# Feed-forward block: token groups and token tiles accumulated side by side in several PSUM banks

## Chip, cores and metric

One core of one Trainium2 chip runs the whole program in a single launch. The metric is the device time of that launch in microseconds (us). Five engines are named below: PE (TensorE; its weight loads stand in the profile as PEld), ACT (ScalarE), DVE (VectorE), POOL (GpSimd) and SP (SyncE, which issues the transfers).

## What is computed

The reference is one inference layer: a combined projection, three branches (sparse attention, a gated linear recurrence, cross-attention), a gated merge, an output projection, and a feed-forward block. The change touches the feed-forward block alone:

```python
u = jax.nn.relu(rms_norm(x, lp['pre_ffn_gain']) @ lp['w_up'])
return x + rms_norm((u * u) @ lp['w_down'], lp['post_ffn_gain'])
```

D_MODEL is 1024, the hidden width 4096. The 1024 prompt tokens and 64 sample tokens go through it together, as 1088 tokens.

## The kernel before

Every float32 product is made from a high and a low part in a 4-byte matmul type: for each slice of 128 along the contraction there are three matmuls, high by high, high by low and low by high, accumulated in one PSUM bank (`three_products`, L195 to L201, where L199 issues the matmul). PSUM has eight banks of 128 x 512.

`block_ffn` (L1827) walks the hidden width in 8 groups of 512 features (N_GRP). Weights come in slabs of 128 x 2048 through a ring of two slots; SP loads a slab, ACT rounds it to the high part (L1924), POOL subtracts to get the low part (L1900) and raises `w_split`. A hidden group takes four slabs: two of w_up, then two of w_down.

**Up.** For each of 4 feature tiles f of 128 and each of three token groups (384, 384 and 320 tokens, `GROUPS`) there is one unit: 8 slices of the contraction, 24 matmuls with the weights stationary and the tokens moving. `ups` holds the 12 units in the order f, then token group. Unit u uses bank u % 4 (B_UP = 4) and waits for `up_free`, the count of relus done. `up_free`, `u_ready` and `acc_done` are set ahead by LEAD, LEAD and 18 at the block's start. ACT takes a finished unit out of PSUM with a relu (L1933) and squares it to the high part u_hi (L1935); DVE squares the same relu in float32 (L1967) and subtracts u_hi to get u_lo (L1971), which raises `u_ready`.

**Down.** For each half of the 1024 output columns and each of 9 token tiles there is one unit: 4 slices of the contraction, 12 matmuls with the tokens' u stationary and 512 columns of w_down moving. The 18 units use banks 4 to 6 in turn (B_DN = 3). PE waits for `u_ready` before the tiles 0, 3 and 6 of the first half (L2019), that is for units 9, 10 and 11 of `ups` in turn. DVE adds a finished bank to the sum `acc` in SBUF (L1977) and raises `acc_done`. Before the first group DVE clears `acc` with 18 memsets (L1961), each of which raises `acc_done` by one.

In the last group DVE also does the closing norm: after the add of down unit d (d above 9) it runs `last_norm` of tile d - 10 (L1985, L1989), for which ACT has squared the tile (L1953) and POOL raised it to the power -0.5 (L1912, L1914). The results leave by transfers from SP (L1888).

PE's order is the program's: up units 0 to 11, then down units 0 to 17, for each group in a loop.

Of the kernel before, what the change touches and what calls it, by code (L numbers as in the profile page):

```python
# [7 lines left out]
P = 128  # L8
# [12 lines left out]
N_TILE = T_PAD // P  # L21
TILE_P = SEQ // P
KT = D_MODEL // P
GROUPS = [(0, 384), (384, 384), (768, T_ALL - 768)]
# [20 lines left out]
ALU, ACT, AX = mybir.AluOpType, mybir.ActivationFunctionType, mybir.AxisListType  # L45
# [28 lines left out]
def rows(i):  # L74
    return P if i < TILE_P else DEC
# [19 lines left out]
def build(nc, io):  # L95
    with ExitStack() as ctx:
# [36 lines left out]
        with ExitStack() as last:  # L133
            weight_ring(g, last, "w2")

            g.big = last.enter_context(nc.sbuf_tensor("big", [P, N_TILE * D_MODEL], F32))
            g.merged = g.big[:, 0:KT * T_ALL].rearrange("p (k t) -> p k t", k=KT)
            block_gate_merge(g)
            g.h_at = -(-nc.sbuf_base // 64) * 64
            g.h_hi = last.enter_context(nc.sbuf_tensor("f_hi", [P, KT, T_PAD], F32R))  # L140
            g.h_lo = last.enter_context(nc.sbuf_tensor("f_lo", [P, KT, T_PAD], F32R))
            block_out(g)
            block_ffn(g)
# [46 lines left out]
def slab_view(g, n, k, cols):  # L190
    s = n % 2
    return [w[:, s, 0:k * cols].rearrange("p (k c) -> p k c", k=k) for w in (g.w_hi, g.w_lo)]


def three_products(pe, out, left, right, k):  # L195

    for kk in range(k):
        for n, (a, b) in enumerate(((0, 0), (0, 1), (1, 0))):
            last = pe.matmul(out, left(a, kk), right(b, kk),  # L199
                             start=(kk == 0 and n == 0), stop=(kk == k - 1 and n == 2))  # L200
    return last  # L201
# [1622 lines left out]
FK = FF_G // P  # L1824


def block_ffn(g):  # L1827
    nc, io = g.nc, g.io
    n0 = g.slab
# [5 lines left out]
    ups = [(f, c0, n) for f in range(FK) for c0, n in GROUPS]  # L1835
    downs = [(half, i) for half in range(2) for i in range(N_TILE)]
    NU, ND = len(ups), len(downs)
    B_UP, B_DN = 4, 3
    LEAD = 4
    with ExitStack() as ctx:  # L1840
        sb = lambda name, shape, dt=F32: ctx.enter_context(nc.sbuf_tensor("ff_" + name, shape, dt))
# [15 lines left out]
        with nc.Block() as block:  # L1857
            @block.sync
            def _(sp):
                def load(i, s):  # L1860

                    n, slot = n0 + 4 * i + s, s % 2
                    sp.wait_ge(g.w_split, n - 1)
                    if s < 2:
                        src = w_up[:, bass.ds(i * FF_G + s * 256, 256)].rearrange("(k p) c -> p k c", p=P)
                        k = KT
                    else:
                        src = w_down[bass.ds(i * FF_G, FF_G), (s - 2) * 512:(s - 1) * 512].rearrange(
                            "(k p) c -> p k c", p=P)
                        k = FK  # L1870
                    sp.dma_start(g.w_raw[:, slot, :].rearrange("p (k c) -> p k c", k=k), src
                                 ).then_inc(g.w_loaded[slot], 16)


                with sp.Fori(0, N_GRP - 1) as i:
                    load(i, 2)
                    load(i, 3)
                    load(i + 1, 0)
                    load(i + 1, 1)
                load(N_GRP - 1, 2)  # L1880
                load(N_GRP - 1, 3)
                sp.wait_ge(up_full, N_GRP * NU)
                sp.dma_start(gain[:], io["post_ffn_gain"][0].partition_broadcast(P)).then_inc(gain_in, 16)
                for t in range(N_TILE):
                    sp.dma_start(x2[0:rows(t), t, :], g.d_x2[row_slice(t), :]).then_inc(g.arrived[t], 16)
                for t in range(N_TILE):
                    sp.wait_ge(y_done, t + 1)
                    sp.dma_start(outs[t], acc[0:rows(t), t, :]).then_inc(y_out, 16)  # L1888
                sp.wait_ge(y_out, 16 * N_TILE)
# [65 lines left out]
            @block.vector  # L1955
            def _(dve):
                V = nc.vector
                V.memset(sq[:, 0, 0:1], 0.0).then_inc(u_ready, LEAD)
                V.memset(sq[:, 0, 1:2], 0.0).then_inc(up_free, LEAD)
                for half, t in downs:  # L1960
                    V.memset(acc[:, t, half * 512:(half + 1) * 512], 0.0).then_inc(acc_done, 1)  # L1961
                dve.wait_ge(acc_done, ND)

                def group(i, after_down):
                    for u, (f, c0, n) in enumerate(ups):
                        dve.wait_ge(up_free, i * NU + u + 1 + LEAD)
                        V.tensor_tensor(sq[:, u % 2, 0:n], relu[:, u % 2, 0:n], relu[:, u % 2, 0:n],  # L1967
                                        ALU.mult).then_inc(sq_made, 1)
                        dve.wait_ge(sq_made, i * NU + u + 1)
                        dve.wait_ge(squared, i * NU + u + 1)  # L1970
                        V.tensor_tensor(u_lo[:, f, c0:c0 + n], sq[:, u % 2, 0:n], u_hi[:, f, c0:c0 + n].bitcast(F32),  # L1971
                                        ALU.subtract).then_inc(u_ready, 1)
                    for d, (half, t) in enumerate(downs):
                        dst = acc[:, t, half * 512:(half + 1) * 512]
                        dve.wait_ge(dn_full, i * ND + d + 1)
                        dve.wait_ge(acc_done, i * ND + d + 1)
                        V.tensor_tensor(dst, dst, g.ps[:, 4 + d % B_DN, :], ALU.add).then_inc(acc_done, 1)  # L1977
                        after_down(d)

                def last_norm(t):  # L1980

                    r = rows(t)
                    a = acc[0:r, t, :]
                    dve.wait_ge(roots, 2 * t + 2)
                    V.scalar_tensor_tensor(out=a, in0=a, scalar=ss[0:r, t:t + 1], in1=gain[0:r, :],  # L1985
                                           op0=ALU.mult, op1=ALU.mult).then_inc(normed, 1)
                    dve.wait_ge(normed, t + 1)
                    dve.wait_ge(g.arrived[t], 32)
                    V.tensor_tensor(a, a, x2[0:r, t, :], ALU.add).then_inc(y_done, 1)  # L1989

                def of_last_group(d):

                    if d == N_TILE:
                        dve.wait_ge(gain_in, 16)
                    if d > N_TILE:
                        last_norm(d - N_TILE - 1)
                    if d == ND - 1:
                        last_norm(N_TILE - 1)

                with dve.Fori(0, N_GRP - 1) as i:  # L2000
                    group(i, lambda d: None)
                group(N_GRP - 1, of_last_group)

            @block.tensor
            def _(pe):
                pe.wait_ge(zeroed, 2)
                x, uu = (g.h_hi, g.h_lo), (u_hi, u_lo)
                with pe.Fori(0, N_GRP) as i:
                    for u, (f, c0, n) in enumerate(ups):
                        if u % 6 == 0:  # L2010
                            pe.wait_ge(g.w_split, n0 + 4 * i + u // 6 + 1)
                        pe.wait_ge(up_free, i * NU + u - B_UP + 1 + LEAD)
                        w = slab_view(g, u // 6, KT, 256)
                        fs, cs = slice((f % 2) * P, (f % 2 + 1) * P), slice(c0, c0 + n)
                        three_products(pe, g.ps[:, u % B_UP, 0:n], lambda a, k: w[a][:, k, fs],
                                       lambda b, k: x[b][:, k, cs], KT).then_inc(up_full, 1)
                    for d, (half, t) in enumerate(downs):
                        if half == 0 and t % 3 == 0:
                            pe.wait_ge(u_ready, i * NU + NU - 2 + t // 3 + LEAD)  # L2019
                        if t == 0:  # L2020
                            pe.wait_ge(g.w_split, n0 + 4 * i + 3 + half)
                        pe.wait_ge(acc_done, i * ND + d - B_DN + 1 + ND)
                        w, c = slab_view(g, half, FK, 512), slice(t * P, (t + 1) * P)
                        three_products(pe, g.ps[:, 4 + d % B_DN, :], lambda a, k: uu[a][:, k, c],
                                       lambda b, k: w[b][:, k, :], FK).then_inc(dn_full, 1)


# [47 lines left out]
```

## Time and profile before

| | us |
|---|---|
| median of 3 runs (2592.42 to 2593.64) | 2592.76 |
| the profiled execution: its span, first to last instruction | 2590.3 |
| feed-forward block in it, first matmul to last | 1804.4 to 2577.6 |

The page gives no other time for the profiled execution than its span; its own time is taken as that span. PE is busy 2391.7 us of it, PEld 2208.2, DVE 1303.8, ACT 724.3 and POOL 707.6. A line of the trace gives an instruction's start, its duration, its engine and line, then output <- inputs. A matmul's recorded duration contains its way through the array and overlaps the next one's, so the pace is read from start to start.

### The profile page before, as it was taken

Reading aid. Unit: us, or ns where it says so; the run is one execution under the profiler, and the core shown is the slowest. Engines: PE = TensorE matmul, PEld = TensorE weight load, DVE = VectorE, ACT = ScalarE, POOL = GpSimd, SP = SyncE. Lnnn points to the kernel's source line nnn. Section 1 sums busy time; section 2 is a strip of 40 time slices with the busy share of each in tenths; the row PEclk is TensorE's granted clock in tenths of the full one; section 3 lists DMA queues with packets and bytes.
Section 4 is the critical chain, followed back from the end, with each engine's and each line's share of the span. In section 5 each row is a group of like instructions: output and inputs, shape, how many; then the busy total and the mean of one; then the engine's idle time right before and its main releaser. Section 6 shows DMA issues by size and latency. Waiting matters only on the chain. (4 is left out here: it accounts for less than half of the span.)

```text
span 2590.3 us, 36896 instructions
## 1 busy us (share of the span) xinstructions
PE 2391.7 (92%) x14604; PEld 2208.2 (85%) x14604; DVE 1303.8 (50%) x2275; ACT 724.3 (28%) x1334; POOL 707.6 (27%) x708
## 2 busy tenths in 40 slices
PE   6999999999999995778888699997999999999998
PEld 5988799999999994566666599897998998998996
DVE  4113469999960513878777344416332332332335
ACT  5223422222122323444544211224221221221222
POOL 2432332121122113555444222115122122122112
PEclk8999999999999996889999899998999999999999
DMA  4352123222222325322210553314111111111103
GB/s 150 104 146 64 34 78 94 79 93 94 84 95 92 102 98 183 87 61 86 82 45 26 169 182 117 98 68 139 41 49 33 48 49 40 41 49 49 32 33 146
DMA packets 205526, 217.48 MB, mean 84 GB/s; under 512 B 25808, under 2 KB 185616, under 8 KB 205392
## 3 DMA queue, kind: packets, MB, share of 16 engines
q1 hardware_dynamic: 205392, 215.66, 26.4%
q8 instruction: 88, 1.44, 0.2%
q14 instruction: 46, 0.38, 0.0%
HBM read 155.26 MB, written 60.36 MB: 83 GB/s over the span
## 5 line engine op out<-in xcount | busy, mean ns | idle before, releaser
L186 POOL TENSOR_TENSOR w_lo<-w_raw,w_hi 128x2048 fp32r<-128x2048 f32 (+2 forms) x48 | 205.7, 4286 | 824.4 <-ACT w_hi L179 824.4
L199 PE MATMUL ps<-h_hi,w_lo 128*128 128x384 f32 (+1 forms) x960 | 313.1, 326 | 0.0
L199 PE MATMUL ps<-h_lo,w_hi 128*128 128x384 f32 (+1 forms) x960 | 312.9, 326 | 0.0
L199 PE MATMUL ps<-h_hi,w_hi 128*128 128x384 f32 (+1 forms) x960 | 312.8, 326 | 0.0
L1900 POOL TENSOR_TENSOR w_lo<-w_raw,w_hi 128x2048 fp32r<-128x2048 f32 x31 | 142.9, 4609 | 589.3 <-ACT w_hi L1924 589.3
L199 PE MATMUL ps<-w_hi,h_hi 128*128 128x256 f32 x1008 | 288.0, 286 | 7.8 <-PEq L437 4.1
L513 ACT ACTIVATE b_stage<-ps 128x256 f32<-128x256 f32 (+4 forms) x254 | 106.6, 420 | 665.6 <-PE ps L199 665.6
L199 PE MATMUL ps<-w_lo,h_hi 128*128 128x256 f32 x1008 | 287.0, 285 | 0.0
L199 PE MATMUL ps<-w_hi,h_lo 128*128 128x256 f32 x1008 | 286.9, 285 | 0.0
L199 PE MATMUL ps<-f_hi,w_hi 128*128 128x384 f32 (+1 forms) x768 | 251.2, 327 | 2.5 <-POOL ff_u_lo L1896 2.5
L199 PE MATMUL ps<-f_hi,w_lo 128*128 128x384 f32 (+1 forms) x768 | 251.1, 327 | 0.0
L199 PE MATMUL ps<-f_lo,w_hi 128*128 128x384 f32 (+1 forms) x768 | 250.9, 327 | 0.0
L1977 DVE TENSOR_TENSOR big<-big,ps 128x512 f32<-128x512 f32 x144 | 98.9, 687 | 272.0 <-PE ps L199 272.0
L199 PE MATMUL ps<-w_hi,ff_u_lo 128*128 128x512 f32 x576 | 224.2, 389 | 0.0
L199 PE MATMUL ps<-w_lo,ff_u_hi 128*128 128x512 f32 x576 | 224.2, 389 | 0.0
L199 PE MATMUL ps<-w_hi,ff_u_hi 128*128 128x512 f32 x576 | 224.1, 389 | 0.0
L199 PEld LDWEIGHTS ps<-w_hi,h_hi 128*128 128x128 f32 x1008 | 195.5, 194 | 10.9 <-issue 6.7
L1967 DVE TENSOR_TENSOR ff_relu_sq<-ff_relu_sq 128x384 f32<-128x384 f32 (+1 forms) x96 | 83.8, 873 | 238.1 <-ACT ff_relu_sq L1933 237.9
L199 PEld LDWEIGHTS ps<-w_lo,h_hi 128*128 128x128 f32 x1008 | 195.5, 194 | 0.0
L199 PEld LDWEIGHTS ps<-w_hi,h_lo 128*128 128x128 f32 x1008 | 195.3, 194 | 0.0
L199 PEld LDWEIGHTS ps<-h_hi,w_hi 128*128 128x128 f32 x960 | 180.2, 188 | 0.0
L199 PEld LDWEIGHTS ps<-h_hi,w_lo 128*128 128x128 f32 x960 | 180.2, 188 | 0.0
(219 smaller groups left out, 5078.0 us busy)
## 6 DMA issues: line engine op xcount, KB each, us to landing
w_raw<-in_w_in SPq DMA_DIRECT2D x34, 1024.0 KB, 5.6
w_raw<-in_w_up SPq DMA_DIRECT2D x16, 1024.0 KB, 5.5
w_raw<-in_w_down SPq DMA_DIRECT2D x16, 1024.0 KB, 5.1
d_gate<-b_stage SPq DMA_DIRECT2D x48, 192.0 KB, 1.8
gm_gate<-d_gate SPq DMA_DIRECT2D x48, 192.0 KB, 2.6
gm_y_raw<-d_y SPq DMA_DIRECT2D x8, 576.0 KB, 4.5
n_x<-in_x_prompt SPq DMA_DIRECT2D x8, 512.0 KB, 5.8
w_raw<-in_w_mem_kv SPq DMA_DIRECT2D x4, 1024.0 KB, 6.2
```

Source lines behind the costliest of these rows:

```text
L186: engine.tensor_tensor(g.w_lo[:, s, 0:size], g.w_raw[:, s, 0:size], g.w_hi[:, s, 0:size].bitcast(F32), ALU.subtract).then_inc(g.w_split, 1)
L199: last = pe.matmul(out, left(a, kk), right(b, kk), start=(kk == 0 and n == 0), stop=(kk == k - 1 and n == 2))
L513: nc.scalar.activation(stage[0:r, n % NS, 0:c], g.ps[0:r, n % NB, 0:c], sl.func).then_inc(staged, 1)
L1900: G.tensor_tensor(g.w_lo[:, slot, :], g.w_raw[:, slot, :], g.w_hi[:, slot, :].bitcast(F32), ALU.subtract).then_inc(g.w_split, 1)
L1967: V.tensor_tensor(sq[:, u % 2, 0:n], relu[:, u % 2, 0:n], relu[:, u % 2, 0:n], ALU.mult).then_inc(sq_made, 1)
L1977: V.tensor_tensor(dst, dst, g.ps[:, 4 + d % B_DN, :], ALU.add).then_inc(acc_done, 1)
```

## The change

All in `block_ffn`. Up: PE goes through each feature tile f once, with the three token groups open at the same time in three banks (banks 0 to 2 for even f, 3 to 5 for odd f; B_UP = 6), and for each contraction slice and product issues the three groups' matmuls one after the other. Down: two token tiles are open at the same time in two banks (the ninth tile alone), and for each contraction slice and product the two tiles' matmuls follow each other. Down units now take the banks (6 + d) % 8, so up and down share banks. The waits are set anew for this.

```diff
-    B_UP, B_DN = 4, 3
+    B_UP = 6
...
-                        V.tensor_tensor(dst, dst, g.ps[:, 4 + d % B_DN, :], ALU.add).then_inc(acc_done, 1)
+                        V.tensor_tensor(dst, dst, g.ps[:, (B_UP + d) % 8, :], ALU.add).then_inc(acc_done, 1)
...
-                    for u, (f, c0, n) in enumerate(ups):
-                        if u % 6 == 0:
-                            pe.wait_ge(g.w_split, n0 + 4 * i + u // 6 + 1)
-                        pe.wait_ge(up_free, i * NU + u - B_UP + 1 + LEAD)
-                        w = slab_view(g, u // 6, KT, 256)
-                        fs, cs = slice((f % 2) * P, (f % 2 + 1) * P), slice(c0, c0 + n)
-                        three_products(pe, g.ps[:, u % B_UP, 0:n], lambda a, k: w[a][:, k, fs],
-                                       lambda b, k: x[b][:, k, cs], KT).then_inc(up_full, 1)
+                    for f in range(FK):
+                        if f % 2 == 0:
+                            pe.wait_ge(g.w_split, n0 + 4 * i + f // 2 + 1)
+                        pe.wait_ge(up_free, i * NU + 3 * f + 2 - B_UP + 1 + LEAD)
+                        if f < 2:
+                            pe.wait_ge(acc_done, i * ND + 13 + 3 * f)
+                        w, fs = slab_view(g, f // 2, KT, 256), slice((f % 2) * P, (f % 2 + 1) * P)
+                        for k in range(KT):
+                            for a, b in ((0, 0), (0, 1), (1, 0)):
+                                for j, (c0, n) in enumerate(GROUPS):
+                                    last = pe.matmul(g.ps[:, (3 * f + j) % B_UP, 0:n], w[a][:, k, fs], x[b][:, k, c0:c0 + n],
+                                                     start=(k == 0 and a + b == 0), stop=(k == KT - 1 and a == 1))
+                                    if k == KT - 1 and a == 1:
+                                        last.then_inc(up_full, 1)
                     for d, (half, t) in enumerate(downs):
-                        if half == 0 and t % 3 == 0:
-                            pe.wait_ge(u_ready, i * NU + NU - 2 + t // 3 + LEAD)
+                        if t % 2:
+                            continue
+                        pair = [t, t + 1] if t + 1 < N_TILE else [t]
+                        for q in pair:
+                            if half == 0 and q % 3 == 0:
+                                pe.wait_ge(u_ready, i * NU + NU - 2 + q // 3 + LEAD)
                         if t == 0:
                             pe.wait_ge(g.w_split, n0 + 4 * i + 3 + half)
-                        pe.wait_ge(acc_done, i * ND + d - B_DN + 1 + ND)
-                        w, c = slab_view(g, half, FK, 512), slice(t * P, (t + 1) * P)
-                        three_products(pe, g.ps[:, 4 + d % B_DN, :], lambda a, k: uu[a][:, k, c],
-                                       lambda b, k: w[b][:, k, :], FK).then_inc(dn_full, 1)
+                        if d + len(pair) > 8:
+                            pe.wait_ge(acc_done, i * ND + ND + d + len(pair) - 8)
+                        w = slab_view(g, half, FK, 512)
+                        for k in range(FK):
+                            for a, b in ((0, 0), (0, 1), (1, 0)):
+                                for q in pair:
+                                    last = pe.matmul(g.ps[:, (B_UP + d + q - t) % 8, :], uu[a][:, k, q * P:(q + 1) * P],
+                                                     w[b][:, k, :], start=(k == 0 and a + b == 0), stop=(k == FK - 1 and a == 1))
+                                    if k == FK - 1 and a == 1:
+                                        last.then_inc(dn_full, 1)
```

## Rows read from the trace of the kernel before

**Rows 1.** The page's slices: PE's granted clock, in tenths, in 40 equal slices.

```profile
PEclk8999999999999996889999899998999999999999
```

**Rows 2.** The chain of work that ended last, its longest piece: start us, us, what.

```profile
1804.36 773.26 PE ps L199 x4032
```

**Rows 3.** Groups of instructions by line and shape, feed-forward block: matmuls, then weight loads.

```profile
L199 PE MATMUL ps<-f_hi,w_hi 128*128 128x384 f32 x512 | 172.2, 336 | 2.5 <-POOL ff_u_lo L1896 2.5
...
L199 PEld LDWEIGHTS ps<-f_hi,w_hi 128*128 128x128 f32 x768 | 144.7, 188 | 3.0 <-DVE ff_relu_sq L1959 2.7
```

**Rows 4.** Timeline of PE in one hidden group: up units 9, 10, 11, down unit 0.

```profile
2227.31 0.34 PE L199 MATMUL ps<-f_hi,w_hi 128*128 128x384 f32 x1
...
2231.32 0.33 PE L199 MATMUL ps<-f_hi,w_lo 128*128 128x384 f32 x1
2231.50 0.33 PE L199 MATMUL ps<-f_hi,w_hi 128*128 128x384 f32 x1
2231.67 0.33 PE L199 MATMUL ps<-f_lo,w_hi 128*128 128x384 f32 x1
...
2235.66 0.31 PE L199 MATMUL ps<-f_hi,w_hi 128*128 128x320 f32 x1
...
2239.17 0.39 PE L199 MATMUL ps<-w_hi,ff_u_hi 128*128 128x512 f32 x1
...
2241.92 0.39 PE L199 MATMUL ps<-w_hi,ff_u_hi 128*128 128x512 f32 x1
```

**Rows 5.** Timeline of the block's start: DVE's memsets, two of PE's first matmuls.

```profile
1803.51 9.68 DVE L1961 MEMSET big<- 128x512 f32 x18
...
1805.16 0.52 PE L199 MATMUL ps<-f_hi,w_lo 128*128 128x384 f32 x1
1805.48 0.52 PE L199 MATMUL ps<-f_hi,w_hi 128*128 128x384 f32 x1
```

**Rows 6.** Timeline of ACT and DVE behind up unit 9 of the same group.

```profile
2231.70 0.49 ACT L1933 ACTIVATE ff_relu_sq<-ps 128x384 f32<-128x384 f32 x1 [3.24 <-PE ps L199]
...
2232.22 0.53 ACT L1935 ACTIVATE ff_u_hi<-ff_relu_sq 128x384 fp32r<-128x384 f32 x1
2232.22 0.56 DVE L1967 TENSOR_TENSOR ff_relu_sq<-ff_relu_sq 128x384 f32<-128x384 f32 x1 [3.18 <-ACT ff_relu_sq L1933]
...
2232.85 0.56 DVE L1971 TENSOR_TENSOR ff_u_lo<-ff_relu_sq,ff_u_hi 128x384 fp32r<-128x384 f32 x1
```

**Rows 7.** Timeline of an earlier stage: matmuls that a DVE instruction let go.

```profile
1467.30 0.44 PE L199 MATMUL ps<-gm_y_hi,w_hi 128*128 128x384 f32 x1 [1.98 <-DVE gm_y_lo L1589]
...
1512.57 1.16 DVE L1589 TENSOR_TENSOR gm_y_lo<-gm_y_raw,gm_y_hi 128x960 fp32r<-128x960 f32 x1 [0.54 <-ACT gm_y_hi L1551]
...
1513.79 0.45 PE L199 MATMUL ps<-gm_y_hi,w_hi 128*128 128x384 f32 x1 [2.29 <-DVE gm_y_lo L1589]
...
1514.07 0.38 PE L199 MATMUL ps<-gm_y_lo,w_hi 128*128 128x384 f32 x1
```

**Rows 8.** Stretches behind these two: length, busy (instructions) by engine, PE's clock, DMA share, GB/s.

```profile
1467.50:1471.00 3.50, 3.50 (x21) 3.50 (x21) 1.41 (x3) 0.72 (x1) 0.00 (x0) 1.00 0.69 219
...
1514.20:1517.70 3.50, 3.50 (x13) 3.50 (x12) 0.00 (x0) 0.00 (x0) 3.25 (x1) 0.51 0.97 339
```

**Rows 9.** Timeline of the closing norm: DVE, and POOL's power for tile 0.

```profile
2555.88 0.69 DVE L1977 TENSOR_TENSOR big<-big,ps 128x512 f32<-128x512 f32 x1 [2.03 <-PE ps L199]
2558.66 0.69 DVE L1977 TENSOR_TENSOR big<-big,ps 128x512 f32<-128x512 f32 x1 [2.09 <-PE ps L199]
2559.26 1.28 DVE L1985 SCALAR_TENSOR_TENSOR big<-big,ff_ss,ff_gain 128x1024 f32<-128x1024 f32 x1
...
2561.72 0.68 DVE L1977 TENSOR_TENSOR big<-big,ps 128x512 f32<-128x512 f32 x1
...
2580.65 0.68 DVE L1977 TENSOR_TENSOR big<-big,ps 128x512 f32<-128x512 f32 x1
...
2558.17 0.55 POOL L1914 TENSOR_TENSOR ff_ss<-ff_ss,ff_expo 128x1 f32<-128x1 f32 x1
```

## The prediction

> **What bounds the kernel now.** I read the chain of waits first. In the feed-forward block it is one piece: 773.26 us of matmuls, all 4032 of them, with no wait on another engine in between [rows 2]. So PE alone sets this stage: whatever makes PE wait there adds to the end in full, and work taken from DVE, ACT or POOL gives nothing. The page's slices come next: from the slice after the one in which the block begins, the 28th, the clock is granted at 90% or more to the end [rows 1].
>
> Then I read the pace from the timeline of PE, start to start. From the last matmul of up unit 9 (2231.32) to the first of unit 11 (2235.66) there are 25 spacings of 384 columns in 4.34 us, 0.1736 each; the 24 of 320 columns of unit 11 take 3.51, 0.146 each; the 12 of 512 columns of down unit 0 take 2.75, 0.229 each [rows 4]. At the block's start the clock is still at half (1.2 GHz) and 384 columns take 0.32 [rows 5], so at 2.4 GHz the columns alone cost 0.16. The surplus is 0.0136 us per matmul, about 14 ns. The whole block follows from this: 8 groups x (8 units of 24 x 0.1736 + 4 units of 24 x 0.146 + 18 units of 12 x 0.229) = 774 us, against 773.
>
> What makes the surplus? The groups by line show as many weight loads (768) as matmuls with these operands (512 of 384 columns and, by the same loop, 256 of 320) [rows 3]: each matmul has its own load. That holds although the second product of `three_products` uses the first one's weights again. Its spacing is no shorter: 2231.50 to 2231.67 (same w_hi) is 0.17, like the average. Nor does a new bank change it: 2231.32 to 2231.50 goes from unit 9's bank to unit 10's and takes 0.18 [rows 4].
>
> **The change, part by part.**
>
> *The matmuls.* Count, shapes and weight loads stay: 2304 up, 1728 down. More neighbours share weights (up) or the moving tile (down), and more neighbours change bank; by the rows just read neither shortens a spacing. I take 0; what it would give otherwise stands under the rivals.
>
> *Alternating sizes.* New is that one matmul of 320 columns stands behind every two of 384. Behind a step up today, 2227.31 to 2231.32 is 23 spacings in 4.01 us against 3.99 at 0.1736: 0.02 lost. Behind a step down, unit 11's 24 spacings take 3.51 against 24 x (320 x 0.16 / 384 + 0.0136) = 3.53: 0.02 gained [rows 4]. There is one such pair of steps per feature tile; with the change there are 24, 768 in all. If all of the loss fell on the next matmul and none of the gain, that would be 15 us; the other way round it would be as much gained. The two nearly cancel, and the rows show no single spacing that is far off; I take 1.5 us, a tenth of the upper end, and keep -12 and 15 as ends.
>
> *The first group's new wait.* For f = 0 PE now waits for `acc_done` at 13 also in the first group, where the count comes from DVE's 18 memsets of `acc`. They take 9.68 us from 1803.51, 0.538 each [rows 5], so the thirteenth ends at 1810.50. PE starts at 1804.36 today [rows 2]. A DVE instruction lets a matmul go 0.06 us after its end (1512.57 + 1.16 to 1513.79) [rows 7]. The start moves to 1810.56: **+6.2 us**. Behind this wait is PE's whole queue, and everything in this block waits for PE. Before, only the down units waited for the memsets, some 47 us later. The f = 1 wait (16 memsets, 1812.1) is over by the time it is reached. Slow first matmuls at half clock come in either case; how many can differ by all of today's cost, about 10 x 0.147 = 1.5 us either way.
>
> *The hand-over from up to down.* Today unit 9 is finished two units (8 us) before the down units need it, and ACT's and DVE's work on it lies beside units 10 and 11. With the change units 9, 10 and 11 end together: behind the last matmul of unit 9 come just one of 384 and one of 320. PE's first pair then waits for `u_ready` of unit 9. That chain stands in the timeline of ACT and DVE: unit 9's last matmul starts at 2231.32 [rows 4]; the relu starts at 2231.70, square and product at 2232.22, the subtraction ends at 2232.85 + 0.56 = 2233.41 [rows 6], 2.09 us after that matmul's start; with 0.06 for the release 2.15. Without a wait the first down matmul would start 0.174 + 0.174 + 0.146 = 0.49 later. That leaves 1.66 us of idle PE. After such a wait the first spacing is 0.28 instead of 0.174 [rows 7], 0.1 more: 1.76 us per group, **8 x 1.76 = 14.1 us**. Units 10 and 11 follow on ACT and DVE some 1.2 us apart and are needed only 5.5 and 16 us later. What two units of matmuls covered is now open, in every group alike. Ends: 1.5 us where the relu starts at once, 2.3 where ACT is held up; 12 to 18 us.
>
> *The other waits of PE.* Between feature tiles the banks are freed by three rounds of relu and square (3 x 1.05 us) [rows 6], and PE needs them a tile of 24 x (2 x 0.1736 + 0.146) = 11.8 us later: 0. The second slab of w_down is rounded once ACT has done its last square and is needed only nine down units (25 us) later, with one instruction of ACT and one of POOL in between: 0. The `acc_done` waits for shared banks lag up to eight units: 0. SP's and POOL's orders stay.
>
> *The closing norm.* In the last group DVE is the slower one: from add 11 to add 17 it takes 2561.72 to 2580.65, 3.16 us per unit [rows 9], PE 2.75. Today it starts on this as add 10 begins (2558.66). With pairs, unit 9 ends just one matmul before unit 10, so add 9 starts at about 2558.43 instead of 2555.88. The norm of tile 0 needs the power, which ends 2.84 us after add 9's start (2558.17 + 0.55) [rows 9]: 2561.27 instead of right behind add 10. The norm (2559.26 to 2561.72, 2.46) then puts add 11 at 2563.78 instead of 2561.72. PE is ahead from there, so this stays until the end: **+2.1 us**; ends 1 and 3.
>
> **Sum.** 6.2 + 14.1 + 2.1 + 1.5 = 23.9 us on an execution whose span is 2590.3; the median of the runs is 2592.8, 0.1% above, and the same sum is put on it: 2616.7, 0.9% slower.
>
> **Rivals.**
>
> *Weights stay in the array (no change).* If consecutive matmuls on one weight tile shared its load, 56 of the 72 matmuls of a feature tile would lose their surplus: of each slice's nine, all but the first on w_hi and the first on w_lo. That is 56 x 32 x 0.0136 = 24.4 us, as much as the waits cost: 2592, within 0.2% (5 us, about what a measurement of this kernel can tell from no change). The down pairs gain nothing, for there the stationary side alternates. It decides only if the load vanishes or costs nothing when repeated, and today's repeated w_hi shows neither [rows 3, 4]. Chance 0.05. The Trainium skill, "TensorE: Matmul & The Clock Gate", Part 2, says that weights usually stay put over many matmuls and so are loaded once and used repeatedly, which speaks for this rival; with its warm spacing of columns plus 2.5 ns the gain would be an estimated 20 us. The trace, with one load per matmul, does not follow it.
>
> *The surplus is the bank's (faster).* If a matmul had to let the one before it finish in the same bank, rotating banks would free up to 4032 x 0.0136 = 55 us: 2562. The one change of bank in the rows costs 0.18, like the rest [rows 4]. Chance 0.02.
>
> *The clock falls at each hand-over (slower still).* After 2.29 us of idle PE the clock was granted at 0.51 for the 3.5 us from 1514.2, which cost 0.49 x 3.5 = 1.7 us; after 1.98 us it stayed at 1.00 [rows 7, 8]. The new idle, read in the same way (from the recorded end of unit 11's last matmul, 0.35 + 0.31 after unit 9's last start [rows 4], to 2.15), is 1.5 us, so I expect no fall. If it fell every time: 8 x 1.7 = 13.6 us more, 2630. Chance 0.10. The Trainium skill, the same page, "A second HAM failure mode: psum-queue depth-cycling", tells of a kernel that cycles through banks and whose short idles between groups made the clock swing; at 1.98 us this trace does not show it.
>
> *Alternating sizes cost in full.* 15 instead of 1.5 us: 2630. Chance 0.08.
>
> **How the numbers follow.** My forecast has the rest, 0.75: 2617. Its own ends without the sizes are 4.7 + 12 + 1 and 7.7 + 18 + 3, 18 to 29 us. Below, a good third of the sizes' gain (5 us) is let in, above, the two slower rivals with a little of these ends: 2605 to 2634. Faster 0.02, same 0.05, slower 0.93.
>
> **What the next profile would show.** PE's first matmul of the block at about 1810.6, released by DVE's memset. Eight idles of PE of about 1.6 us in the block, each ended by L1971, with the chain of waits going through L1933, L1967 and L1971 there. Add 17 starts some 5 us behind the last matmul, 3 today. As many loads as matmuls, spacings of 0.173 and 0.147. I would be wrong if loads are fewer than matmuls, if spacings are shorter by 13 ns, or if PE passes from up to down without idling.

## The result and the profile after

The change takes 2619.3 us (median of 4 runs, 2617.5 to 2622.4) against 2592.8: a ratio of 1.0101, with a 95% interval of 1.0087 to 1.0116. The forecast was 2617, in 2605 to 2634.

The page of the kernel after shows the longer span, the same number of matmuls and weight loads, a clock as high as before, and a chain that ended last with the two new lines L2019 (up) and L2038 (down). Also new in it are, with small shares, L1961, L1971, L1967, L1933 and L1914:

```profile
span 2617.3 us, 36752 instructions
...
PE 2397.6 (92%) x14604; PEld 2211.6 (84%) x14604; DVE 1259.9 (48%) x2275; ACT 717.8 (27%) x1334; POOL 709.8 (27%) x708
...
PEclk8999999999999997899999899997999999999999
...
PE ps L2019 15%; PE ps L2038 15%; DVE big L1961 0%; DVE big L1985 0%; POOL ff_ss L1912 0%; DVE ff_u_lo L1971 0%; ACT ff_relu_sq L1953 0%; DVE ff_relu_sq L1967 0%; ACT ff_relu_sq L1933 0%; DVE big L1977 0%; POOL ff_ss L1914 0%; DVE big L1989 0%; POOLq L1857 0%; DVEq L1970 0%; ACTq L1857 0%
```

Where the kernel before had one piece of 773.26 us [rows 2], the chain in order of time now has a break in every group (start us, us, what). An up part counts 286 matmuls in it and not 288, because the chain leaves PE behind the last matmul of unit 9; units 10 and 11 end one matmul each later. ACT's relu of about 0.5 us lies between that and L1967 and is not among the pieces listed:

```profile
1810.12 49.60 PE ps L2019 x286
1860.28 0.56 DVE ff_relu_sq L1967
1860.90 0.57 DVE ff_u_lo L1971
1861.59 49.27 PE ps L2038 x216
1910.86 47.69 PE ps L2019 x286
1959.09 0.56 DVE ff_relu_sq L1967
1959.71 0.57 DVE ff_u_lo L1971
1960.40 49.23 PE ps L2038 x216
```

All of PE's waits in the block stand in two lines (who waited for whom: us in total, times, longest):

```profile
PE ps L2038 <- DVE ff_u_lo L1971: 12.4, 8, 1.6
PE ps L2019 <- DVE big L1961: 8.7, 1, 8.7
```

The first wait, close up, in the timeline of the second group. The last three up matmuls, of units 9, 10 and 11, start at 1958.19 as one merged row; ACT and DVE then work off unit 9 while PE stands still:

```profile
1958.19 0.66 PE L2019 MATMUL ps<-f_hi,w_lo 128*128 128x384 f32 x3
...
1958.56 0.49 ACT L1933 ACTIVATE ff_relu_sq<-ps 128x384 f32<-128x384 f32 x1 [9.19 <-PE ps L2019]
1959.09 0.56 DVE L1967 TENSOR_TENSOR ff_relu_sq<-ff_relu_sq 128x384 f32<-128x384 f32 x1 [8.82 <-ACT ff_relu_sq L1933]
...
1959.71 0.56 DVE L1971 TENSOR_TENSOR ff_u_lo<-ff_relu_sq,ff_u_hi 128x384 fp32r<-128x384 f32 x1
...
1960.40 0.72 PE L2038 MATMUL ps<-w_hi,ff_u_hi 128*128 128x512 f32 x2 [1.55 <-DVE ff_u_lo L1971]
1960.96 0.62 PE L2038 MATMUL ps<-w_lo,ff_u_hi 128*128 128x512 f32 x2
```

These rows answer to [rows 6]: the durations are the same, but they now end in a matmul. From 1958.19 to 1960.40 are 2.21 us; without the wait the first down matmul would have come after 0.49 (two spacings of 384 columns and one of 320), so 1.72 are lost. Two spacings of 512 columns then take 0.56 instead of 0.45, the slow restart.

The start, as DVE's memsets and PE's first matmuls (answer to [rows 5]):

```profile
1803.10 9.68 DVE L1961 MEMSET big<- 128x512 f32 x18
...
1810.12 1.27 PE L2019 MATMUL ps<-f_hi,w_hi 128*128 128x384 f32 x3 [8.69 <-DVE big L1961]
```

The closing norm (answer to [rows 9]): the adds 9 and 10 are one merged row now, DVE then idles 1.59 us until POOL has the power for tile 0, add 11 comes at 2588.59 and add 17 at 2607.53:

```profile
2583.15 1.28 DVE L1977 TENSOR_TENSOR big<-big,ps 128x512 f32<-128x512 f32 x2 [4.52 <-PE ps L2038]
2586.03 1.28 DVE L1985 SCALAR_TENSOR_TENSOR big<-big,ff_ss,ff_gain 128x1024 f32<-128x1024 f32 x1 [1.59 <-POOL ff_ss L1914]
...
2588.59 0.69 DVE L1977 TENSOR_TENSOR big<-big,ps 128x512 f32<-128x512 f32 x1
...
2607.53 0.68 DVE L1977 TENSOR_TENSOR big<-big,ps 128x512 f32<-128x512 f32 x1
```

The chain in order of time does not go through that power at this place. It has PE's matmuls up to the last of down unit 11 and then add 11:

```profile
2553.15 35.42 PE ps L2038 x155
2588.59 0.70 DVE big L1977
```

And the groups by line (answer to [rows 3]) have a weight load for each matmul, as before: 512 and 256 matmuls, 768 loads.

```profile
L2019 PE MATMUL ps<-f_hi,w_hi 128*128 128x384 f32 x512 | 131.5, 338 | 8.7 <-DVE big L1961 8.7
...
L2019 PE MATMUL ps<-f_hi,w_hi 128*128 128x320 f32 x256 | 80.1, 313 | 0.0
...
L2019 PEld LDWEIGHTS ps<-f_hi,w_hi 128*128 128x128 f32 x768 | 132.2, 189 | 9.4 <-DVE big L1961 8.9
```

The clock stayed up through the idles: a stretch that holds one of them, and the block from 1814.0 on, behind the slow start (columns as in [rows 8]).

```profile
1957.00:1960.40 3.40, 1.85 (x12) 1.56 (x11) 1.25 (x3) 1.77 (x4) 0.00 (x0) 1.00 0.00 0
...
1814.00:2602.00 788.00, 775.58 (x4021) 705.84 (x4019) 201.50 (x345) 150.23 (x235) 148.38 (x42) 1.00 0.14 46
```

### The profile page after: what moved, and what is told of

It reads as the page before. It is cut to its first block and busy times, and to the rows that moved or that the text cites. A ratio compares the mean times of both kernels' runs of the same rounds, so it can differ in the third digit from the quotient of the medians.

```text
span 2617.3 us, 36752 instructions
## 1 busy us (share of the span) xinstructions
PE 2397.6 (92%) x14604; PEld 2211.6 (84%) x14604; DVE 1259.9 (48%) x2275; ACT 717.8 (27%) x1334; POOL 709.8 (27%) x708
## 5 line engine op out<-in xcount | busy, mean ns | idle before, releaser
L1977 DVE TENSOR_TENSOR big<-big,ps 128x512 f32<-128x512 f32 x144 | 93.5, 684 | 277.5 <-PE ps L2038 277.5
L1967 DVE TENSOR_TENSOR ff_relu_sq<-ff_relu_sq 128x384 f32<-128x384 f32 (+1 forms) x96 | 51.0, 531 | 302.7 <-ACT ff_relu_sq L1933 302.7
L2038 PE MATMUL ps<-w_hi,ff_u_hi 128*128 128x512 f32 x576 | 183.5, 391 | 12.4 <-DVE ff_u_lo L1971 12.4
L2038 PE MATMUL ps<-w_lo,ff_u_hi 128*128 128x512 f32 x576 | 182.6, 389 | 0.0
L2038 PE MATMUL ps<-w_hi,ff_u_lo 128*128 128x512 f32 x576 | 182.5, 389 | 0.0
L199 PEld LDWEIGHTS ps<-h_lo,w_hi 128*128 128x128 f32 x960 | 180.2, 188 | 0.0
L2019 PE MATMUL ps<-f_hi,w_hi 128*128 128x384 f32 (+1 forms) x768 | 170.2, 329 | 8.7 <-DVE big L1961 8.7
L753 DVE MAX8 ix_m<-ix_work 128x8 f32<-128x384 f32 (+6 forms) x191 | 168.2, 881 | 6.6
```

The costliest lines, as they stand in the source:

```text
L199: last = pe.matmul(out, left(a, kk), right(b, kk), start=(kk == 0 and n == 0), stop=(kk == k - 1 and n == 2))
L753: link(v.max(m8, sc if it == 0 else left))
L1977: V.tensor_tensor(dst, dst, g.ps[:, (B_UP + d) % 8, :], ALU.add).then_inc(acc_done, 1)
L2019: last = pe.matmul(g.ps[:, (3 * f + j) % B_UP, 0:n], w[a][:, k, fs], x[b][:, k, c0:c0 + n], start=(k == 0 and a + b == 0), stop=(k == KT - ...
L2038: last = pe.matmul(g.ps[:, (B_UP + d + q - t) % 8, :], uu[a][:, k, q * P:(q + 1) * P], w[b][:, k, :], start=(k == 0 and a + b == 0), stop= ...
```

## The experiments

The stages ahead of the block differ by up to 2.4 us between the profiled executions, so besides the ratio each kernel is compared from DVE's first memset of `acc` to the end of the span, all from its profiled execution. "Up" is the time of the up part of the second group, from its first matmul's start to where the next would follow without a wait. The first group begins at half clock (granted 0.50 from 1804.4 to 1806.0 in the kernel before), and its up part is 1.5 to 2.2 us longer than that of the second group, differently in each execution; a difference of under about 0.7 us from memset to end therefore says nothing by itself, and the column "up" is the finer measure.

| kernel | first memset | first matmul | last matmul starts | span | memset to end | up |
|---|---|---|---|---|---|---|
| before | 1803.5 | 1804.4 | 2577.2 | 2590.3 | 786.8 | 47.44 |
| the change | 1803.1 | 1810.1 | 2602.0 | 2617.3 | 814.2 | 47.99 |
| e1, no start wait | 1803.3 | 1804.2 | 2595.9 | 2611.2 | 807.9 | 47.99 |
| e2, last tile serial | 1804.8 | 1811.8 | 2588.0 | 2603.3 | 798.5 | 47.84 |
| e3, down single | 1804.8 | 1811.8 | 2603.9 | 2617.0 | 812.2 | 47.99 |
| e4, up serial | 1805.0 | 1812.1 | 2585.4 | 2600.7 | 795.7 | 47.44 |
| e5, even groups | 1802.8 | 1809.8 | 2596.7 | 2612.0 | 809.2 | 47.36 |
| e6, three mended | 1803.1 | 1804.0 | 2580.0 | 2593.2 | 790.0 | 47.84 |
| e7, equal groups | 1805.0 | 1812.1 | 2619.8 | 2635.1 | 830.0 | 49.95 |
| e8, mended and even | 1802.6 | 1803.5 | 2575.7 | 2588.8 | 786.2 | 47.36 |
| e9, before, even groups | 1802.8 | 1803.6 | 2576.3 | 2589.4 | 786.6 | 47.44 |

For the kernel before the 47.44 are read from the first up and the first down matmul of the second group:

```profile
1902.45 0.33 PE L199 MATMUL ps<-f_hi,w_hi 128*128 128x384 f32 x1
...
1949.89 0.39 PE L199 MATMUL ps<-w_hi,ff_u_hi 128*128 128x512 f32 x1
```

**e1: without the wait of the first group.**

```diff
+        cleared = sem("cleared")
...
+                V.memset(sq[:, 0, 2:3], 0.0).then_inc(acc_done, ND)
                 for half, t in downs:
-                    V.memset(acc[:, t, half * 512:(half + 1) * 512], 0.0).then_inc(acc_done, 1)
-                dve.wait_ge(acc_done, ND)
+                    V.memset(acc[:, t, half * 512:(half + 1) * 512], 0.0).then_inc(cleared, 1)
+                dve.wait_ge(cleared, ND)
```

> The change, but PE's first group no longer waits for the memsets of acc (they are counted on a semaphore of their own; acc_done is set ahead by 18 at once). Theory (the start costs what the thirteenth memset ends later): PE's first matmul of the block about 0.8 us after DVE's first memset of acc instead of 7.0, and the whole 6.2 us come off the time: 2613, ratio to the kernel before about 1.008. Rival (the start is covered, because DVE is not ready for the first unit's squares before the memsets end): PE starts early but a bank is not freed in time, and the time stays near 2619.

Measured: 2614.1 us, ratio 1.008 (1.006 to 1.0099). Timeline of DVE and of PE at the block's start:

```profile
1803.34 9.67 DVE L1963 MEMSET big<- 128x512 f32 x18
...
1804.16 1.00 PE L2021 MATMUL ps<-f_hi,w_hi 128*128 128x384 f32 x2 [2.51 <-POOL ff_u_lo L1897]
```

PE starts 0.8 us after the first memset instead of 7.0, and of the stretch from the memset to the end 814.2 - 807.9 = 6.3 us are gone. The start was not covered by anything.

**e2: the last feature tile in the old order.**

```diff
-                        for k in range(KT):
-                            for a, b in ((0, 0), (0, 1), (1, 0)):
-                                for j, (c0, n) in enumerate(GROUPS):
...
+                        three = list(enumerate(GROUPS))
+                        for part in ([[v] for v in three] if f == FK - 1 else [three]):
+                            for k in range(KT):
+                                for a, b in ((0, 0), (0, 1), (1, 0)):
+                                    for j, (c0, n) in part:
...
```

> The change, but the last feature tile of each group (f = 3) takes its three units one after the other, as the kernel before does; the first three tiles stay side by side. Theory (the hand-over is open because unit 9 ends last together with 10 and 11): the eight idles of 1.55 us before the first down matmul are gone, 8 x 1.8 = 14 us, and a quarter of the loss from alternating sizes (1.1 us): 2604, ratio about 1.004. Rival (PE waits there for something else, the split of w_down or the shared banks): the idles stay at 1.5 us or shrink to some other length, and the time stays above 2612.

Measured: 2605.5 us, ratio 1.0055 (1.0038 to 1.0073). PE's waits in the block are down to one line:

```profile
PE ps L2021 <- DVE big L1961: 8.7, 1, 8.7
```

Memset to end falls by 814.2 - 798.5 = 15.7 us, for about 15 expected (8 x 1.8 and 1.1), and the idles before the down units are gone altogether. So neither the split of w_down nor the shared banks, which this run keeps as they are, hold PE there: the rival fails, and the hand-over is the cause.

**e3: down units one at a time.**

```diff
-                        if t % 2:
-                            continue
-                        pair = [t, t + 1] if t + 1 < N_TILE else [t]
+                        pair = [t]
```

> The change, but the down units are accumulated one after the other, one bank at a time (banks and waits as in the change). Theory (pairs only make the closing norm start later): add 10 no longer waits for its pair, the stretch from the last matmul to the end goes from 15.1 back to 12.7 us, the pace of 0.227 per matmul of 512 columns does not change: 2617, ratio about 1.009. Rival (rotating two banks makes the down matmuls faster): spacings above 0.227 and a time above 2619.

Measured: 2611.7 us, ratio 1.0077 (1.0058 to 1.0096). The median came 5 us lower than expected, with runs from 2609 to 2619. The profile is clearer: from the last matmul's start to the end 13.1 us as in the kernel before (15.3 with the change), and memset to end 2.0 us less. Add 10 of the last group stands alone and the norm follows it without an idle, then add 11:

```profile
2585.34 0.69 DVE L1977 TENSOR_TENSOR big<-big,ps 128x512 f32<-128x512 f32 x1 [2.09 <-PE ps L2036]
2585.95 1.28 DVE L1985 SCALAR_TENSOR_TENSOR big<-big,ff_ss,ff_gain 128x1024 f32<-128x1024 f32 x1
...
2588.40 0.68 DVE L1977 TENSOR_TENSOR big<-big,ps 128x512 f32<-128x512 f32 x1
```

The down part of a group is as long with pairs as without: in the chain of e3 a piece of 216 down matmuls is 49.27 us, with the change 49.27 or 49.23. So the pairs gave nothing and cost the 2 us.

**e4: all up units one after the other, with the waits and banks of the change.**

```diff
...
+                        three = list(enumerate(GROUPS))
+                        for part in ([[v] for v in three] if True else [three]):
...
+                                    for j, (c0, n) in part:
...
```

> The change, but the up units are accumulated one after the other in their six banks, with the waits of the change (one set per feature tile). Theory: what is left of the loss is the start (6.2 us) and the closing norm (2.4 us); hand-over (14.4) and alternating sizes (4.4) are gone: 2601, ratio about 1.003. Rival (weights used by neighbours do save something, and the waits hide it): then the up part gets longer by more than it does in the kernel before, over 47.44 us per group.

Measured: 2602.4 us, ratio 1.0032 (1.0019 to 1.0044), 18.5 us less from memset to end. Its chain in order of time:

```profile
1910.83 47.44 PE ps L2021 x288
1958.26 48.99 PE ps L2040 x216
```

47.44 us per up part, to the hundredth that of the kernel before. So the order of the up units costs (47.99 - 47.44) + 1.72 + 0.10 = 2.37 us per group, 8 x 2.37 = 19 us. The stretch shows 18.5; of the rest 0.4 is the first group at half clock, which was that much longer in this execution. The weights that neighbours share give nothing back that the waits could have hidden: unit after unit, the up part is shorter and not longer.

**e5: token groups of 384, 352 and 352.**

```diff
-    ups = [(f, c0, n) for f in range(FK) for c0, n in GROUPS]
+    TOK = [(0, 384), (384, 352), (736, 352)]
+    ups = [(f, c0, n) for f in range(FK) for c0, n in TOK]
...
-                                for j, (c0, n) in enumerate(GROUPS):
+                                for j, (c0, n) in enumerate(TOK):
...
-                            if half == 0 and q % 3 == 0:
-                                pe.wait_ge(u_ready, i * NU + NU - 2 + q // 3 + LEAD)
+                            if half == 0 and q in (0, 3, 5):
+                                pe.wait_ge(u_ready, i * NU + NU - 2 + (0, 3, 5).index(q) + LEAD)
```

> The change with token groups of 384, 352 and 352 instead of 384, 384 and 320 in this block (the same 1088 columns; the down units' waits for u_ready stand at the tiles 0, 3 and 5). Theory (the up part is 0.55 us per group longer than before because 320 columns alternate with 384): with a step half as large the loss halves or better, the up part takes at most 47.72 us per group against 47.99, and the time falls by 2 to 4 us. Rival (three open banks or the return to a bank cost it, whatever the sizes): 47.99 as with the change.

Measured: 2614.1 us, ratio 1.0082 (1.0068 to 1.0097); memset to end 5.0 us less. The timeline of PE in the second group, first and last three up matmuls:

```profile
1909.86 0.66 PE L2020 MATMUL ps<-f_hi,w_hi 128*128 128x384 f32 x3
...
1956.73 0.66 PE L2020 MATMUL ps<-f_hi,w_lo 128*128 128x384 f32 x3
```

46.87 us, and 0.173 + 2 x 0.16 for the last three: 47.36. With the change the first of the same rows is

```profile
1910.69 0.51 PE L2019 MATMUL ps<-f_hi,w_hi 128*128 128x384 f32 x2
```

and the last stands above, at 1958.19: 47.50 + 0.49 = 47.99. The loss is gone: 5.0 us, where 2 to 4 were expected. Three open banks by themselves are not the cause, for this run has them too; the loss goes with 320 columns among 384.

**e6: the mendings of e1, e2 and e3 together.** The edits are those three.

> The change with three of its costs undone at once: PE's first group does not wait for the memsets (as in e1), the last feature tile takes its units one after the other (as in e2), the down units are single (as in e3). Theory (the terms are independent and nothing else is lost): 27.4 us from DVE's first memset to the end come back but for the alternating sizes of three tiles (about 3.3 us), so 790 us from the first memset to the end against 786.8 of the kernel before, ratio about 1.001. Rival (side by side accumulation gains something that the waits hid): under 786.8; or (another wait comes up once these are gone): over 793.

Measured: 2594.9 us, ratio 1.0011 (1.0002 to 1.0021), 790.0 us from memset to end, what the terms gave; the 3.2 us above the kernel before are the up part's 8 x (47.84 - 47.44), the loss of the three tiles that are still side by side. PE's one wait of the block is the one that the kernel before has too:

```profile
PE ps L2023 <- POOL ff_u_lo L1897: 2.5, 1, 2.5
```

**e7: three groups of 384.** The padding columns, which are zero, are computed too.

```diff
-    ups = [(f, c0, n) for f in range(FK) for c0, n in GROUPS]
+    TOK = [(0, 384), (384, 384), (768, 384)]
+    ups = [(f, c0, n) for f in range(FK) for c0, n in TOK]
...
-                                for j, (c0, n) in enumerate(GROUPS):
+                                for j, (c0, n) in enumerate(TOK):
```

> The change with three token groups of 384 each (1152 columns: the padding, which is zero, is computed too and not used by the output). All up matmuls are of 384 columns, so no sizes alternate. Theory (only alternating sizes cost): every spacing is 0.173, the up part takes 8 x 36 x 0.1733 = 49.9 us per group; the surplus per matmul is 13.3 ns, as in the kernel before, although two of three neighbours change bank and 56 of 72 keep their weights. Rival (rotation of three banks costs): 50.5 us. Rival (kept weights or other banks save the surplus): under 48 us.

Measured: 2636.9 us in a single run, an up part of 49.95 us for 288 matmuls, 0.1734 each. In the timeline of PE each row holds the three groups' matmuls of one product:

```profile
1962.31 0.68 PE L2020 MATMUL ps<-f_lo,w_hi 128*128 128x384 f32 x3
1962.83 0.68 PE L2020 MATMUL ps<-f_hi,w_lo 128*128 128x384 f32 x3
1963.35 0.68 PE L2020 MATMUL ps<-f_hi,w_hi 128*128 128x384 f32 x3
1963.87 0.68 PE L2020 MATMUL ps<-f_lo,w_hi 128*128 128x384 f32 x3
```

Within a row the weights stay, and the bank changes at every matmul (not at two of three, as the expectation has it). From the second row to the third w_lo gives way to w_hi, from the third to the fourth w_hi stays. Every step is 0.52, three times 0.173. The surplus of 13 ns is neither the changed weight's nor the bank's; each matmul has its own weight load here as before, so a cost of the load itself is not ruled out.

**e8: e6 with the groups of e5.**

> The three mendings of e6 and the token groups of e5 together. Theory (terms add up): the 0.4 us per group that alternating sizes still cost in e6 go too, 790.0 - 8 x 0.45 = 786.4 us from DVE's first memset to the end, 0.4 us under the kernel before, which no time of the whole run can tell from it: ratio 1.000. Rival (side by side accumulation gains something once nothing hides it): under 785. Rival (even groups cost elsewhere): over 788.

Measured: 2591.3 us, ratio 0.9999 (0.9987 to 1.0012), 786.2 us from memset to end, an up part of 47.36 in its chain:

```profile
1901.69 47.36 PE ps L2024 x288
1949.05 48.99 PE ps L2041 x216
```

This is the best that the experiments point to: accumulation side by side, left in three of the four feature tiles and with its costs taken out, equals the kernel before; the half microsecond by which the stretch is shorter can't be told in the whole run.

**e9: the kernel before with even groups.**

> The kernel before with token groups of 384, 352 and 352 in this block and nothing else. Theory (the loss hangs on the step from 320 to 384 columns): the up part goes from 47.44 to about 47.38 us per group, with one step of each kind per feature tile; from DVE's first memset to the end 786.3 instead of 786.8. Rival (in unit order the loss comes from the change of the feature tile, not from the size): 47.44 stays.

Measured: 2591.2 us in a single run. The up part stays at 47.44, so the theory missed here: in unit order the small loss per feature tile doesn't grow with the step from 320 or 352 to 384. That the change of the feature tile makes it, as the rival has it, is not shown either: in e7, where all columns are 384, the tiles 1 to 3 of a group take 72 x 173.3 ns and nothing more, though the order there is side by side. The 0.2 us less from memset to end lie in the first group, where PE started 0.1 us sooner after the memset and its up part took 0.15 less; the later groups are the same.

## Why the prediction was right

*The start.* Forecast +6.2 us; from DVE's first memset to PE's first matmul it is 7.02 us instead of 0.85, +6.17. e1 took out 6.3.

*The hand-over.* Forecast 1.66 us of idle and 0.1 of slow restart per group, 14.1 in all; measured 1.72 and 0.10, 14.5 in all. e2 took it out together with a quarter of the loss from sizes. The chain of relu, product and subtraction read in the kernel before was right to a few hundredths (the subtraction ends 2.08 us after the last matmul of unit 9 starts, 2.09 forecast; the release took 0.13, not 0.06), and so was the view that it had been hidden by units 10 and 11 and by nothing else.

*The closing norm.* Forecast +2.1; 15.3 instead of 13.1 us behind the last matmul's start, +2.2, and e3 took it out. Add 17 stands 5.1 us behind the end of the last matmul (2602.0 + 0.39 to 2607.53), where 5 were forecast and 3.0 stood before. The account of it was only half right, and the size came out with some luck. The forecast has DVE's norm hold up add 11 and PE ahead from there. But units 11 and 12 are a pair too: unit 11 ends only one matmul before unit 12, and the chain shows add 11 at 2588.59 behind PE, not behind the norm. DVE by its own pace would have come to add 11 about 0.1 us sooner (1.15 us from the start of L1989 to the next add elsewhere, 1.24 here). Two delays of almost the same length lie side by side, so that the power sooner would by itself have given nothing, and unit 11 sooner 0.1 us at most; single down units (e3) took away both. The forecast's own rows also give 2561.27 + 2.46 = 2563.73 for add 11, not 2563.78: +2.0.

*Alternating sizes.* This term was mis-sized: taken at 1.5 us within -12 to 15, it measured (47.99 - 47.44) x 8 = 4.4 us. The step that failed is "the two nearly cancel", and with it the choice of a tenth of the upper end: loss and gain were both read as 0.02 us from rows that go to 0.01. From the starts of the same trace in ns, the unit of 384 columns behind a step up takes 28.5 ns more than 24 x 173.3, nearly all of it in its first five spacings, and the unit of 320 takes 8.5 ns less than 24 x 146.7, so 20 ns are left for each feature tile, or 0.08 us per up part. With the change a round of 384, 384 and 320 takes 500 ns instead of 493.3 (47.99 less the 47.36 of even groups, over 4 x 24 rounds), a loss of about 7 ns; about 4 of them stand in the spacing behind the 320. That is a third of what a whole pair of steps loses in unit order, not a tenth. That the loss grows with the step was not borne out either (e9). The range of -12 to 15 held the term, and it is a sixth of the sum.

*The sum.* 6.2 + 14.5 + 4.4 + 2.2 = 27.3, of 27.4 us by which the stretch from memset to end grew; the last 0.1 is the first group at half clock. The block began 0.4 earlier in this execution, so 27.0 us lie between the two spans. Forecast 23.9; 2.9 of the difference of 3.4 is the sizes' term, 0.4 the hand-over's. One check in the forecast agreed by luck: 774 us for the block against 773. Its 0.229 per down matmul is that of the first unit behind the up part; the whole down part runs at 48.99 / 216 = 0.227, 3.8 us less over the block, and the slow first matmuls, which the 774 leave out, add 1.7. No term of the sum hangs on it.

*The rivals.* Weights that stay would have shown as fewer loads or shorter spacings; there are as many loads as matmuls, and e4 and e7 show the same pace with neighbours that share weights and with neighbours that don't. The page of the Trainium skill that speaks of weights loaded once ("TensorE: Matmul & The Clock Gate", Part 2) does not describe these matmuls: the page of the profile has 14604 of them and 14604 loads. The bank's rival fell with e7 and with the down units, whose piece of the chain is 48.99 us both in pairs (e4) and one by one (e8). The clock stayed at 1.00 through eight idles of 1.55 us. The swinging clock of which the Trainium skill tells (same page, "A second HAM failure mode: psum-queue depth-cycling") was not met here.

## What to carry to other kernels

Accumulating several outputs side by side makes them finish together: the read-out that a staggered order hides behind the next unit's matmuls comes into the open wherever the next stage needs the first of them, at the length of the whole chain from PSUM to operand less what is still issued behind the first (here 2.2 less 0.5, 1.7 us each time). Sharing a stationary tile between neighbours gave nothing here, where the profile shows as many weight loads as matmuls; count both before reordering for it. A wait that is set anew for shared buffers must be checked in its first round too, where its count may come from an initialisation that nobody had to wait for.

## What the runs showed that was not expected

Matmuls of 320 columns that alternate with 384 cost 7 ns a round (two of 384 and one of 320) more than each size by itself, and 352 with 384 cost nothing: 47.99, 47.36 and (384 only, for more columns) 49.95 us, where 13.3 ns and the columns at 2.4 GHz give 47.36, 47.36 and 49.92. In unit order 320 and 352 alike lose 0.08 us per up part (47.44). Side by side with even groups this goes, the only gain that the order showed: 8 x 0.08 = 0.6 us. It is not the step from 352 to 384 alone that loses in unit order: in e8 the last tile is serial behind rounds of 384, 352 and 352, and its first unit loses nothing. What in PE makes either of these losses, and what the 13 ns behind every matmul are, was not tried further and stays open.
